# Indexed prompt attention: tile preparation and index scores one period ahead, three score buffers

## The diff under test

In the new kernel period p attends tile p-1 and selects for tile p as before, but prepares tile p+1 and forms its index scores in the same period. So at the start of a period the scores to select from are there already.

- DVE: `begin` opens the period; then each of the 11 steps does its head, a piece of the work for tile p+1 (squares at k = 0, normalise at k = 1, `weigh` at k = 4, 6, 8, 10) and three rounds; the 31st round and `finish` close it.
- PE: keys are turned at step 2, index scores formed at steps 3, 5, 7 and 9, queries turned at the end of the period, behind `features` (the turning of the attended tile's rows).
- A third `score` buffer. All uses of `side_ps` now take turns by two counters, `side_filled` and `side_read`; PE and ACT wait for their own last operation on the bank ahead of raising them.
- `AttendUnits` (used in the layer-1 prompt attention too) loses the buffers `prob`: the exponentials are written over `lg`, and `largest` waits for the turning of head n-2 in place of its exponentials.
- SP issues the convolution's loads of tile t-1 behind the row load of tile t+1.

```diff
@@ AttendUnits
-            last = pe.transpose(self.t_ps[:, j, :], self.prob[n % 2][:, j * P:(j + 1) * P], ident[:, :])
+            last = pe.transpose(self.t_ps[:, j, :], self.lg[n % 2][:, j * P:(j + 1) * P], ident[:, :])
...
-            dve.wait_ge(self.exp_done, n - 1)
+            dve.wait_ge(self.p_transposed, n - 1)
...
-        if n >= 2:
-            act.wait_ge(self.p_transposed, n - 1)
@@ sync
+                    if t >= 2:
+                        sp.wait_ge(conv_made, t - 1)
                     if t:
-                        sp.wait_ge(conv_made, t)
-                    load_conv(t)
+                        load_conv(t - 1)
@@ scalar
+                        if p and k < NH:
                             att.exponentials(act, first + k, width(u))
+                        if p and 1 <= k <= NH:
+                            att.copy_turned(act, first + k - 1, p)
+                        if ahead < TILES:
+                            if k == 0:
+                                prepare(ahead)
+                            if k == 2:
+                                turned_keys(ahead)
+                            if selects(ahead) and index_at(k) is not None:
+                                index(ahead, index_at(k))
+                    if p:
                         features(u)
+                    if ahead < TILES:
+                        turned_queries(ahead)
@@ tensor
+                def free_side():
+                    n = next(fill)
+                    if n:
+                        pe.wait_ge(side_read, n)
...
                     for j, (a, b) in enumerate(parts(t)):
-                        if i + j:
-                            pe.wait_ge(idx_relu, index_before(t, i) + j)
+                        free_side()
                         pe.matmul(side[:, 0:b - a], qiT[half, i // 2, :], KiT[half, a:b], start=True, stop=True)\
-                          .then_inc(idx_summed, 1)
+                          .then_inc(side_filled, 1)
...
+                    for k in range(STEPS):
+                        if p:
+                            one(p - 1, k)
+                        if ahead < TILES:
+                            if k == 2:
+                                turn_keys(ahead)
+                            if selects(ahead) and index_at(k) is not None:
+                                index(ahead, index_at(k))
+                    if p:
+                        features(p - 1)
+                    if ahead < TILES:
+                        turn_queries(ahead)
@@ vector
+                    if selects(p):
+                        top.begin(dve, step, picked, mask_of(p), n)
+                    for k in range(STEPS):
+                        if p:
+                            one(u, k)
+                        if ahead < TILES:
+                            if k == 0:
+                                squares(ahead)
+                            if k == 1:
+                                normalise(ahead)
+                            if selects(ahead) and k and index_at(k - 1) is not None:
+                                weigh(ahead, index_at(k - 1))
+                        if selects(p):
+                            for b in itertools.islice(rounds, 3 if k < STEPS - 1 else None):
+                                top.round(dve, step, picked, b, n)
+                    if selects(p):
+                        top.finish(dve, step, picked, mask_of(p), n)
```

More of the change, by code:

```diff
@@ L1215, in prepare, with filled, turned_keys, turned_queries @@
                     act.activation(rms[:, 1, :], rms[:, 0, :], ACT.Sqrt).then_inc(rms_made, 1)
-                def turned(t):
+                fill = itertools.count(1)
+                def filled():
+                    act.wait_ge(side_filled, next(fill))
+                def turned_keys(t):
                     cols = slice(t * P, (t + 1) * P)
-                    act.wait_ge(q_T, t + 1)
+                    filled()
+                    act.copy(KT[:, cols], side_ps[:, 0, :]).then_inc(keys_copied, 1)
+                    act.copy(qiT[:, :, :], side_ps[:, 1:3, :]).then_inc(keys_copied, 1)
+                    act.copy(KiT[:, cols], side_ps[:, 3, :]).then_inc(keys_copied, 1)
+                    act.wait_ge(keys_copied, 3 * t + 3)
+                    act.sem_inc(side_read, 1)
+                def turned_queries(t):
+                    filled()
                     if t >= 2:
@@ L1236, in index @@
                         act.activation(rel[i % 2][:, a:b], side[:, 0:b - a], ACT.Relu).then_inc(idx_relu, 1)
+                        act.wait_ge(idx_relu, index_before(t, i) + j + 1)
+                        act.sem_inc(side_read, 1)
                 def features(u):
                     for i in range(2):
-                        act.wait_ge(cat_T, 2 * u + i + 1)
+                        filled()
                         act.copy(featT[:, 4 * i:4 * i + 4, u * P:(u + 1) * P], side_ps[:, :, :]).then_inc(cat_copied, 1)
[L1243 to L1252, removed]
-                            att.exponentials(act, first + k, width(u))
[L1254 to L1258, removed]
@@ new lines, in features @@
+                        act.wait_ge(cat_copied, 2 * u + i + 1)
+                        act.sem_inc(side_read, 1)
+                prepare(0)
+                turned_keys(0)
+                turned_queries(0)
+                for p in range(TILES + 1):
+                    u, first, ahead = p - 1, (p - 1) * NH, p + 1
+                    for k in range(STEPS):
+                        if p and k < NH:
+                            att.exponentials(act, first + k, width(u))
+                        if p and 1 <= k <= NH:
[8 more added lines that the diff above has]
+                    if p:
@@ L1268, in turn, with turn_keys @@
+                def turn_keys(t):
                     pe.wait_ge(kn_ready, t + 1)
[L1269 to L1272, removed]
                     pe.wait_ge(kid_copied, 2 * t + 2)
+                    free_side()
                     pe.transpose(side_ps[:, 0, :], qn[:, 4, :, :].rearrange("p a d -> p (a d)"), ident[:, :])
@@ L1277, in turn, with turn_queries @@
                     pe.transpose(side_ps[:, 3, :], kid[:, :, :].rearrange("p a d -> p (a d)"), ident[:, :]).then_inc(k_T, 1)
+                    pe.wait_ge(k_T, t + 1)
+                    pe.sem_inc(side_filled, 1)
+                def turn_queries(t):
+                    free_side()
+                    for g in range(4):
+                        last = pe.transpose(side_ps[:, g, :], qn[:, g, :, :].rearrange("p a d -> p (a d)"), ident[:, :])
+                    last.then_inc(q_T, 1)
+                    pe.wait_ge(q_T, t + 1)
+                    pe.sem_inc(side_filled, 1)
                 def index(t, i):
@@ L1317, in features @@
                         last.then_inc(cat_T, 1)
-                for t in range(TILES + 1):
-                    if t:
-                        one(t - 1, 0)
-                    if t < TILES:
-                        turn(t)
-                    for k in range(1, NH + 2):
-                        if t:
-                            one(t - 1, k)
-                        if selects(t) and k <= IDXH:
-                            index(t, k - 1)
-                    if t:
-                        features(t - 1, index_before(min(t + 1, TILES)))
+                        pe.wait_ge(cat_T, 2 * u + i + 1)
+                        pe.sem_inc(side_filled, 1)
+                turn_keys(0)
+                turn_queries(0)
+                for p in range(TILES + 1):
+                    ahead = p + 1
+                    for k in range(STEPS):
[10 more added lines that the diff above has]
+                        turn_queries(ahead)
             @block.vector
@@ new lines, in _ @@
+                squares(0)
+                normalise(0)
+                for p in range(TILES + 1):
+                    u, ahead, n = p - 1, p + 1, width(p)
+                    rounds = iter(top.BITS)
+                    if p < TILES and not selects(p):
+                        dve.sem_inc(mask_made, 1)
+                    if selects(p):
+                        top.begin(dve, step, picked, mask_of(p), n)
+                    for k in range(STEPS):
+                        if p:
[12 more added lines that the diff above has]
+                        top.finish(dve, step, picked, mask_of(p), n)
+                        step(dve.tensor_scalar(mask_of(p), top.flag[:, 0:n], -NEG, NEG, ALU.mult, ALU.add), picked)
+                        step(dve.tensor_tensor(mask_of(p), mask_of(p), causal(p), ALU.add), mask_made)
```

77 lines of the change are left out of this document (24 added, 53 removed).

## The program it belongs to

```python
    rel = jax.nn.relu(jnp.einsum('bthd,bsd->bths', qi.astype(f32), kidx.astype(f32)))
    score = jnp.einsum('bths,bth->bts', rel, wi.astype(f32)) * (IDX_HEADS * IDX_DIM) ** -0.5
    score = jnp.where(s_pos[None, None, :] <= t_pos[None, :, None], score, NEG)
    _, idx = lax.top_k(score, n_keep)
    k_sel, v_sel = gather_kv(idx)
...
    logits = jnp.einsum('bthgd,btnhd->bthgn', qg, k_sel).astype(f32) * HEAD_DIM ** -0.5 + bias
    p = masked_softmax(logits, (dist >= 0)[:, :, None, None, :])
    o = jnp.einsum('bthgn,btnhd->bthgd', p, v_sel.astype(f32))
...
    y_b, conv_state = short_conv(cg * xin, zero_buf, conv_w, conv_b)
    out = jnp.concatenate([o_a, bg * y_b], axis=-1) @ w_out
```

## Baseline

| what | value |
|---|---|
| median of 3 runs | 5140.11 us (5137.6 to 5141.79) |
| the profiled execution, its own time | 5135.6 us |
| span of its trace | 5133.8 us |
| the stage of the change, in the trace | about 531 to 1216 us |
| its periods 2 to 8 begin at | 579.8, 655.4, 734.9, 824.1, 928.0, 1040.0, 1167.1 us |

### Profiler output for the unedited kernel

The page is one execution under the profiler, slowest core; times in us unless marked ns, Lnnn a source line. Parts: engine busy times, 40 slices in busy tenths (PEclk is TensorE's granted clock), DMA queues, the critical chain, the costliest instruction groups (busy, mean ns, idle before and its releaser), DMA issues. The chain is left out here.

```text
span 5133.8 us, 47163 instructions
## 1 busy us (share of the span) xinstructions
PE 3695.7 (72%) x15097; PEld 2214.3 (43%) x15098; DVE 1782.3 (35%) x3982; ACT 897.8 (17%) x1649; POOL 585.4 (11%) x812
## 2 busy tenths in 40 slices
PE   5699444455285899939969999334778657689994
PEld 1244223333143444424438888233556533334442
DVE  1200467763614111140016665344554311311113
ACT  0200221212001000020013332112343300100001
POOL 0000331114100000010011111012211110000001
PEclk8899566666677999969979999565788868789997
DMA  9621201001113796131211000131000031276563
GB/s 336 235 79 51 86 25 35 20 15 53 38 38 122 285 322 225 57 121 68 76 62 44 30 15 15 33 99 40 18 17 2 34 103 40 101 291 221 177 223 121
DMA packets 235819, 510.40 MB, mean 99 GB/s; under 512 B 29589, under 2 KB 86765, under 8 KB 234744
## 3 DMA queue, kind: packets, MB, share of 16 engines
q1 hardware_dynamic: 211676, 430.02, 24.3%
q0 software_dynamic: 16768, 52.57, 3.0%
q10 hardware_dynamic: 7180, 25.35, 1.3%
HBM read 439.13 MB, written 80.87 MB: 101 GB/s over the span
## 5 line engine op out<-in xcount | busy, mean ns | idle before, releaser
L762 PE MATMUL z_ps<-w_cols,featT 128*128 128x438 f32 (+1 forms) x1664 | 626.6, 537 | 4.0 <-PEq L113 4.0
L762 PEld LDWEIGHTS z_ps<-w_cols,featT 128*128 128x128 f32 x1664 | 315.3, 191 | 314.5 <-issue 314.5
L2280 PE MATMUL g_ps<-wg,xT 128*128 x736 | 327.6, 598 | 1.7 <-issue 0.8
L2297 PE MATMUL y_ps<-wd,hT 128*128 x736 | 326.8, 597 | 1.3
L2280 PE MATMUL u_ps<-wu,xT 128*128 x736 | 323.4, 592 | 0.0
L2337 DVE TENSOR_TENSOR hid<-sg,u_ps 128x512 f32<-128x512 f32 x46 | 31.6, 687 | 608.1 <-PE u_ps L2280 608.1
L787 DVE COPY z_cols<-z_ps 128x438 f32<-128x438 f32 (+1 forms) x52 | 32.1, 617 | 600.7 <-PE z_ps L762 502.0
L997 ACT ACTIVATE prob<-lg,nmax 128x128 f32<-128x128 f32 (+7 forms) x192 | 143.7, 748 | 484.5 <-DVE nmax L980 481.7
L846 PE MATMUL mix_ps<-w_out_cols,featT 128*128 128x512 f32 x512 | 221.9, 594 | 0.0
L2280 PEld LDWEIGHTS g_ps<-wg,xT 128*128 128x128 f32 x736 | 141.4, 192 | 179.8 <-issue 179.8
L2280 PEld LDWEIGHTS u_ps<-wu,xT 128*128 128x128 f32 x736 | 140.0, 190 | 175.8 <-issue 175.8
(11 more groups left out here) (742 smaller groups left out, 5776.0 us busy)
## 6 DMA issues: line engine op xcount, KB each, us to landing
wg<-in_w_expert_gate SPq DMA_DIRECT2D x32, 2048.0 KB, 8.3
wu<-in_w_expert_up SPq DMA_DIRECT2D x32, 2048.0 KB, 9.5
wd<-in_w_expert_down SPq DMA_DIRECT2D x32, 2048.0 KB, 9.9
w_ada<-in_w_ada SPq DMA_DIRECT2D x24, 2048.0 KB, 17.1
y_slots<-y_rows ACTq DMA_DIRECT2D x46, 512.0 KB, 8.0
cx<-z_even SPq DMA_DIRECT2D x24, 512.0 KB, 4.8
w_cols<-in_o_w_in SPq DMA_DIRECT2D x12, 886.0 KB, 6.7
z_odd<-z_cols SPq DMA_DIRECT2D x48, 221.5 KB
```

What stands on the lines that cost most here:

```text
L762: last = pe.matmul(acc[q % 4][:, 0:n], featT[:, k, m * P:(m + 1) * P], w[i % 2][:, k, 0:n], start=(k == 0), stop=(k == KC - 1))
L2280: last = pe.matmul(ps[:, :], xT[:, j, :], wt[:, ring, j, :].rearrange("p one f -> p (one f)"), start=(j == 0), stop=(j == KC - 1))
L2297: last = pe.matmul(y_ps[:, cols], hT[:, f, :], X.down[:, ring, f, cols] .rearrange("p one f -> p (one f)"), start=(f == 0), stop=(f == FC ...
```

## Timing with the edit

Faster: a run takes 1.7% less time than it did.

The changed kernel takes 5052.9 us (median of 4 runs, 5046.9 to 5060.2), the kernel before 5139.9 in the same comparison: ratio 0.983, interval 0.9815 to 0.9849. The gain is 87 us where 101 were forecast. The profiled execution took 5055.1 us with a span of 5053.5.

What follows compares the result with a forecast made beforehand. The stage was bound by a stretch set by PE and ACT plus one set by DVE in each period. From 5135.6 us: -137.6 + 0.6 + 26 + 10 = -101, so 5034.6, median 5039; range 5008 to 5066.

Steps and rivals of the forecast that it cites:

- Rounds under the waits: Periods 2 to 7: three DVE rounds behind every head cover PE's chain for the next tile, removing waits: -137.6 us.
- Rival 4: Each head's `largest` waits for a full PE and ACT round trip behind the rounds: slower, 5266 us; chance 0.02.
- rival 3: Only the relu waits go; each head still finds its logits late, 41.6 us return: 5081 us; chance 0.06.
- PE's chain: Between two `largest`: PE's values, index product and logits outlast DVE's step, at heads 4 and 6: +10 us.
- Rival 2: PE at 1.2 GHz becomes the bound, with waits of 21 us and some 5 more: 5055 us; chance 0.2.
- The port: Rounds' last two-tensor DVE operations wait for POOL on the shared SBUF port in periods 2 to 7: +26 us.
- The start: Period 1: POOL's late start and last product +8.7 us; tile 2's work gone from later periods -8.1; net +0.6.
- Period 8, "stays as it is": Period 8 of the stage keeps its length of 48.5 us.
- At nothing: Parts priced at nothing: exponentials over `lg`, waits on `side_ps`, turning of features and queries, load issue from period 2.

Runs made afterwards that it cites:

- The halves: Changed kernel with the two parts of an index product put into consecutive steps, weighings but the last a step later: 5029.1 us, 0.978 of the kernel before.
- the moved rounds: Changed kernel with more DVE rounds in steps where PE has index products, fewer elsewhere: 5039.0 us, 0.980 of the kernel before.
- the one-tensor form: Changed kernel with the round's last operation as a tensor_scalar, its second input a per-lane scalar: 5054.6 us, 0.982 of the kernel before.
- the early load: Changed kernel with the first convolution's loads issued behind the row load of tile 1, as before the change: 5048.3 us, 0.984 of the kernel before.

## Afterwards

### Why the prediction was right, and where it was off

The time lay in the range, and the mechanism held: the waits of periods 2 to 7 gave way to rounds. That the stage's total came within 10 us is in part luck: the waits came out 27 us worse than forecast, and DVE's own work 14 us better. Step by step:

- *Rounds under the waits, -137.6 us.* Right in kind. Rival 4 is out: a head's `largest` doesn't wait for a round trip. So is rival 3: logits are late at 11 of the 48 heads.
- *PE's chain, 10 us.* Mis-sized: 36.5 us are waited. Three parts make the difference. First, "waits near zero" for the relu was wrong. The step said "Only heads 4 and 6 are hit, as no logits follow the products at steps 7 and 9"; but the weighings of steps 8 and 10 follow them, and in these steps DVE has no `largest` ahead of the weighing. These are the 13.1 us, priced at nothing. Second, features and queries at the end of a period were put under "DVE's 31st round, `finish` and the next `begin`". Period 1 has only the last of these: 4.1 us. Third, the rest, 19.3 us, stands at heads 4 and 6 of periods 2 to 6, as the step said. It had taken a point between 0 (all at 2.4 GHz) and 21 (all at 1.2 GHz); but the index products all ran at the lower level, as their 2.07 us a part show. Periods 3 to 6 lost 18.6 us, more than the 14 (the terms in the brackets add up to 14.6) priced for that case, and period 7, priced at 7, lost nothing. The halves remove 14.7 of the 19.3 and the moved rounds all, which shows this chain and not PE's total as the cause.
- *Rival 2.* Its condition came true in good part: the granted clock of periods 2 to 6 is 0.50 to 0.62, near the lower of its two levels (0.50), and PE needs 33 us more for the stage's matmuls. Its time, 5055, is closer to the result than the forecast's. But its reason, that PE becomes the bound as a whole, is not what happens: with as much PE work and a clock of 0.61 the stretch loses another 27 us when halves are spread over the steps.
- *The port, 26 us.* Right in mechanism, shown by the one-tensor form, and 18.3 in size. The count was good (34 for 30); the mean lengthening was 0.54 us, not 0.87. At heads 2, 3 and 5 of periods 3 to 7 the first round's operation is lengthened by 0.47 to 1.01 us, not far below the 0.5 to 1.2 of the step. But in period 2, priced the highest (6 us), only 1.1 are lost: its first rounds at heads 2, 3 and 5 aren't lengthened. And at head 4 of periods 3 to 6, where a weighing stands ahead of the rounds, it is 0.20 to 0.60. DVE's other operations take 6.2 us less, so that its busy time over the stage rose by 12.1 (446.9 to 459.0) where 26 were predicted. Of the 6.2, 2.8 are an operation of `begin` (L1029, now L1027), which stood inside POOL's last operation in all six periods before. The Trainium skill ("SBUF — State Buffer", section "Who interferes with whom") lets a DVE instruction with two SBUF inputs contend with a GpSimd instruction that reads SBUF, and the trace agrees, down to one element per lane.
- *The start, +0.6 us.* The first convolution started at 566.80, and 566.4 was predicted; but the stage itself began 2.8 us later in this trace (540.0 for 537.2). Counted from its first operation POOL starts 5.2 us later than before, not 7.5, and the agreement is chance. Period 2 starts 53.5 us on, where 51.4 were predicted: period 1's +8.7 is +10.9. The step had POOL set its pace and gave 1.2 us to the rest; the early load shows 4.9 us for POOL's late start and leaves 6.0 for the work that moved in.
- *Period 8, "stays as it is".* 4.2 us shorter, with the clock at 0.91 for 0.79. From the last mask to the end it is 47.7 or 47.8 us in the three profiles with the order of before (one of them with the exponentials in place) and 43.5 to 45.5 in the seven with the new one; the 45.5 stood at a clock of 0.84, though two at 0.92 took 44.4. That the clock is the cause is argued from the same matmuls, not shown by an experiment.
- *At nothing:* the exponentials in place cost nothing that a run could tell; whether they gave 3 us of the stage is open.
- *Rival 4's price.* Its sum doesn't follow: 360 us of waiting in place of 138 are 222 more, not 120. Nothing hangs on it, since the case didn't come.

The sum, against the forecast's stage: waits of periods 2 to 7 +27 (-101 for -128), DVE's own work -14 (+12 for +26), period 8 -4, and DVE's idle time in period 1 +1 (+1.8 for +0.6) make +10, which is what was measured (91 for 101). The whole program's gain of 87, against the 91 of the stage, is inside the scatter of the rest.

### What to carry to other kernels

When work is moved under a selection, write down for each step of the slower engine's program what stands between two of its waits, and check every consumer behind it, not only the one that usually waits: here the weighings in steps without a `largest` were missed. Check the first and the last period by themselves, as their cover is another. And where the piece that is late can be cut (two parts of an index product), try spreading it over two steps: here that gave 26 us of the stage, and moving the cover 21.5.

### What the runs showed of the hardware

- An operation of one element per lane with two tensors in SBUF went from 0.16 us to as much as 1.17 us beside POOL's two-tensor operations; with the second input as a per-lane scalar it stayed at 211 to 216 ns in all 186 cases.
- That form is not free: 214 ns against 160 for as much data. L1034, which also takes its scalar from memory, has 214 too. The one-element TENSOR_SCALAR of the selection's start takes 154.
- With more elements per lane having one tensor doesn't keep POOL out: a TENSOR_SCALAR of four elements per lane, its scalar a constant, took 0.17 us alone and up to 1.19 beside POOL.
- Period 8, with the same 224 matmul records, took 47.8 us at a granted clock of 0.79 and 43.6 at 0.91. Its own order was as before; the periods ahead of it had been rearranged.
- In the new order every part of 512 keys of the index products took 2.07 us, where 18 of 24 had taken 1.12 before, though the mean granted clock of periods 2 to 7 hardly moved (0.61 before, 0.59 now).
